# Sums of squares for six block norms: eight chunks summed on TensorE, or added on VectorE first

## The edit

At four norms (after `hy_out`, `mla_out` and both `x_o`) the six early matmuls go. VectorE adds the squares of chunks 2 to 5 to those of chunks 0 and 1, and then 1 to 0, after its work on the third bank and before that on the fourth. TensorE does one matmul on that sum after the fourth bank, ahead of the two for the last chunks. At the two norms after `mix_out`, VectorE adds all eight chunks into one, pair by pair, the last pair after the fourth bank, and TensorE does one matmul; ScalarE takes the squares between its `split_high` instead of after the four of them.

```diff
-        norm_bank = []
-
-        def norm_begun_pe(sq):
-            norm_bank.append(acquire("act"))
-            for c in range(DC - 2):
-                if c % 2 == 0:
-                    TE.wait_ge(S["squares"], S.nth(TE, "squares"))
-                mm(ps[:, norm_bank[0], 0:T], C["ones"], sq[:, c, :], start=(c == 0), stop=False, skip_group_check=True)
-
         def norm_ended_pe(sq):
-            b = norm_bank.pop()
+            b = acquire("act")
+            S.nth(TE, "squares", DC // 2 - 1)
+            TE.wait_ge(S["squares_summed"], S.nth(TE, "squares_summed"))
+            mm(ps[:, b, 0:T], C["ones"], sq[:, 0, :], start=True, stop=False, skip_group_check=True)
             TE.wait_ge(S["squares"], S.nth(TE, "squares"))
             for c in (DC - 2, DC - 1):
                 m = mm(ps[:, b, 0:T], C["ones"], sq[:, c, :], start=False, stop=(c == DC - 1), skip_group_check=True)
             m.then_inc(S["tile_for_act"], 1)
             frees(b, "roots")
 
-        def output_steps_pe(steps, sq):
-            for _ in range(DC // 2 - 1):
-                next(steps)
-            norm_begun_pe(sq)
-            for _ in steps:
-                pass
+        def summed_norm_pe(sq):
+            b = acquire("act")
+            S.nth(TE, "squares", DC // 2)
+            TE.wait_ge(S["squares_summed"], S.nth(TE, "squares_summed"))
+            mm(ps[:, b, 0:T], C["ones"], sq[:, 0, :], start=True, stop=True).then_inc(S["tile_for_act"], 1)
+            frees(b, "roots")
+
+        squares_at = []
+
+        def squares_made(c):
+            squares_at.append(S.nth(SE, "squares", 0))
+
+        def add_squares_dve(sq, c0, last):
+            VE.wait_ge(S["squares"], squares_at.pop(0))
+            if c0 == 0:
+                return
+            VE.tensor_tensor(sq[:, 0:2, :], sq[:, 0:2, :], sq[:, c0:c0 + 2, :], ALU.add).then_inc(S["dve_step"], 1)
+            VE.wait_ge(S["dve_step"], S.nth(VE, "dve_step"))
+            if last:
+                VE.tensor_tensor(sq[:, 0, :], sq[:, 0, :], sq[:, 1, :], ALU.add).then_inc(S["squares_summed"], 1)
+                VE.wait_ge(S["squares_summed"], S.nth(VE, "squares_summed"))
...
# hy_out; mla_out and x_o alike
-            output_steps_pe(split_steps("hy_out", z.h_high, h_low, DC, D, "dve", "residual_in", first="x_split"), zp.sq)
+            for _ in split_steps("hy_out", z.h_high, h_low, DC, D, "dve", "residual_in", first="x_split"):
+                pass
...
                 gated_bank(b, mod_cols(0, 2))
+                if b == 2:
+                    for k in range(3):
+                        add_squares_dve(zp.sq, 2 * k, k == 2)
             x_complete()
...
# cross_pe, after mix_out and one piece of x_k
-            block_norm_pe(z.sq)
+            summed_norm_pe(z.sq)
...
# cross_act
-            for _ in range(4):
+            for c in range(0, DC, 2):
                 split_high()
-            for c in range(0, DC, 2):
                 SE.wait_ge(S["residual_in"], S.nth(SE, "residual_in"))
                 norm_squares(x[:, c:c + 2, :], z.sq[:, c:c + 2, :])
+                squares_made(c)
...
# cross_dve
             for b in range(4):
                 residual_bank(b)
                 split_low()
+                if b > 0:
+                    add_squares_dve(z.sq, 2 * (b - 1), False)
             x_complete()
+            add_squares_dve(z.sq, 6, True)
             split_low()
```

More of the change, by code:

```diff
@@ L640, in block_norm_act @@
                 SE.wait_ge(S["squares"], S.nth(SE, "squares"))
+                if parts == "residual_in" and c < DC - 2:
+                    squares_made(c)
             if parts:
@@ L1892, in mla_pe @@
                 between(g)
-            output_steps_pe(split_steps("mla_out", z.h_high, h_low, DC, D, "dve", "residual_in", first="x_split"), zp.sq)
+            for _ in split_steps("mla_out", z.h_high, h_low, DC, D, "dve", "residual_in", first="x_split"):
+                pass
         def mla_act():
@@ L3382, in cross_pe @@
             values(3)
-            output_steps_pe(split_steps("x_o", z.h_high, h_low, DC, D, "dve", "residual_in", first="x_split"), z.sq)
+            for _ in split_steps("x_o", z.h_high, h_low, DC, D, "dve", "residual_in", first="x_split"):
+                pass
         def mem_tile(L):
@@ L3525, in cross_dve @@
                 residual_bank(b)
+                if b == 2:
+                    for k in range(3):
+                        add_squares_dve(z.sq, 2 * k, k == 2)
             x_complete()
```

## The program it belongs to

```python
def rmsnorm(x, g):
    return x * lax.rsqrt(jnp.mean(x * x, axis=-1, keepdims=True) + EPS) * g

# first_block, two layers (hybrid_mixer, then mla_mixer)
x = x + g1 * y                                             # y ends with hy_w_out, mla_w_out
h = rmsnorm(x, norm_ffn[layer]) * (1.0 + sc2) + sh2
x = x + g2 * peer_ffn(h, ...)
# second_block, twice
h = h + mixed @ w_out[i]
h = h + cross_attention(rmsnorm(h, ln_x[i]), ...)          # ends with x_wo
hn = rmsnorm(h, ln_mlp[i])
h = h + jnp.square(jax.nn.relu(hn @ mlp_w1[i])) @ mlp_w2[i]
```

## Where the time went without the edit

| | before |
|---|---|
| time, median of 3 runs | 3369.7 us (3359.57 to 3377.28) |
| profiled execution: its time, its span | 3361.07 us, 3359.3 us |
| TensorE matmul busy | 3239.5 us (96%), 23252 instructions |
| TensorE weight load busy | 2989.5 us (89%) |
| VectorE busy | 2103.7 us (63%) |
| ScalarE busy | 1764.3 us (53%) |
| GpSimd busy | 689.6 us (21%) |
| chain of waits that ended last, by engine | PE 84%, DVE 7%, ACT 4%, POOL 2%, DMA 2%, issue 2% |

### Profiler output for the unedited kernel

The page is one execution under the profiler, slowest core; times in us unless marked ns, Lnnn a source line. Parts: engine busy times, 40 slices in busy tenths (PEclk is TensorE's granted clock), DMA queues, the critical chain, the costliest instruction groups (busy, mean ns, idle before and its releaser), DMA issues.

```text
span 3359.3 us, 56032 instructions
## 1 busy us (share of the span) xinstructions
PE 3239.5 (96%) x23252; PEld 2989.5 (89%) x23252; DVE 2103.7 (63%) x3159; ACT 1764.3 (53%) x2691; POOL 689.6 (21%) x288
## 2 busy tenths in 40 slices
PE   6999999999999889999999999999999999999999
PEld 6888999998888889999988886989999879899898
DVE  7755956657777557946655556575655456755554
ACT  4534556664454545566654554455455445555462
POOL 0002986650000005976620000002000000020000
PEclk9989999999999999999999999999999999999999
DMA  7533554458887424544456664433434733244355
GB/s 260 173 129 125 184 175 141 144 185 279 277 272 247 164 103 147 184 159 140 145 194 194 197 192 157 151 105 138 170 145 159 192 116 116 95 178 166 119 183 138
DMA packets 265519, 565.82 MB, mean 168 GB/s; under 512 B 15470, under 2 KB 94002, under 8 KB 264498
## 3 DMA queue, kind: packets, MB, share of 16 engines
q1 hardware_dynamic: 265268, 562.25, 50.6%
HBM read 561.16 MB, written 1.05 MB: 167 GB/s over the span
## 4 chain that ended last, share of the span: by engine, by line
PE 84%; DVE 7%; ACT 4%; POOL 2%; DMA 2%; issue 2%; DVEq 0%; SPq 0%; ACTq 0%
PE ps L403 8%; PE ps L405 8%; PE ps L404 8%; PE ps L2103 7%; PE ps L2104 7%; PE ps L2105 7%; PE ps L2187 7%; PE ps L2188 7%; PE ps L2189 7%; PE ps L2153 3%; PE ps L433 3%; POOL uvr_split L2510 2%; DVE ring_split L502 2%; PE ps L435 2%; PE ps L565 1%
## 5 line engine op out<-in xcount | busy, mean ns | idle before, releaser
L2510 POOL TENSOR_TENSOR uvr_split<-uvr,high_split 128x1024 fp32r<-128x1024 f32 x172 | 423.7, 2467 | 1001.1 <-ACT high_split L2234 1001.1
L2105 PE MATMUL ps<-consts_sb_split,uvr_split 128*128 128x256 f32 x2048 | 571.0, 279 | 0.0
L2234 ACT ACTIVATE high_split<-uvr 128x1024 fp32r<-128x1024 f32 x342 | 361.1, 1056 | 230.8 <-PE ps L2189 180.8
L405 PE MATMUL ps<-uvr_split,ring_split 128*128 128x256 f32 x1680 | 470.8, 280 | 0.0
L502 DVE TENSOR_TENSOR ring_split<-big,high_split 128x2048 fp32r<-128x2048 f32 x111 | 253.6, 2285 | 250.6 <-ACT high_split L494 249.9
L502 DVE TENSOR_TENSOR ring_split<-big,hot_split 128x2048 fp32r<-128x2048 f32 (+2 forms) x111 | 250.5, 2257 | 249.6 <-ACT hot_split L494 248.9
L2104 PE MATMUL ps<-ht_split,high_split 128*128 128x256 f32 x1440 | 403.5, 280 | 0.0
L2188 PE MATMUL ps<-uvr_split,hot_split 128*128 128x512 f32 x1024 | 398.5, 389 | 0.0
L2103 PE MATMUL ps<-consts_sb_split,high_split 128*128 128x256 f32 x1376 | 392.8, 285 | 3.0 <-ACT big L551 1.6
L2105 PEld LDWEIGHTS ps<-consts_sb_split,uvr_split 128*128 128x128 f32 x2048 | 385.0, 188 | 0.0
L405 PEld LDWEIGHTS ps<-uvr_split,ring_split 128*128 128x128 f32 x1680 | 316.9, 189 | 0.0
(11 more groups left out here) (499 smaller groups left out, 8601.3 us busy)
## 6 DMA issues: line engine op xcount, KB each, us to landing
uvr<-peer_uv SPq DMA_DIRECT2D x512, 512.0 KB, 3.8
big<-mlp_w SPq DMA_DIRECT2D x32, 2048.0 KB
big<-w_in SPq DMA_DIRECT2D x26, 2048.0 KB
uvr<-mod_w SPq DMA_DIRECT2D x62, 512.0 KB, 6.5
big<-peer_w_q SPq DMA_DIRECT2D x8, 2048.0 KB
big<-hy_w_in SPq DMA_DIRECT2D x6, 2048.0 KB
big<-mod_w SPq DMA_DIRECT2D x18, 512.0 KB, 4.8
big<-mod_w SPq DMA_DIRECT2D x8, 1024.0 KB
```

The costliest lines, as they stand in the source:

```text
L405: m = mm(out, wl, x_high[:, k, :], start=False, stop=en)
L2105: return mm(out, w_low, x_high, start=False, stop=stop, **kw)
L2234: SE.activation(expert_high(L, e), expert(L, e), ACT.Copy).then_inc(S["expert_high"], 1)
L2510: GE.tensor_tensor(expert_low(L, j), expert(L, j), expert_high(L, j).bitcast(F32), ALU.subtract)\
```

## A guess before measuring

TensorE, busy 96% of the span and holding 84% of the chain, was taken as the bound; 12.2 us at four norms and twice 1.5 us after mix_out gave 15 us off 3369.7 us: 3355 us, range 3346 to 3367 us.

## Timing with the edit

New time over old: 0.9949, so faster.

The changed kernel takes 3353.15 us (median of 7 runs, 3346.27 to 3360.05), against 3369.7 us before (7 runs here, with the same median and range as the 3 above); the ratio is 0.9949, with a 95% interval of 0.9930 to 0.9967. The profiled execution took 3346.77 us, its span 3345.0 us against 3359.3 us.

The account below looks back on a forecast made before the run.

Parts of the forecast that it names:

- Four output layers, 3.1 us each, 12.2 us in all: Between third and fourth bank, without the norm's twelve records, TensorE's stream gets back about 3.1 us; four norms give 12.2 us.
- VectorE has room for the additions there: At the second x_o, VectorE's additions end near 3161.5, before the fourth bank ends near 3164.
- the way to a slower kernel that was thought strongest: Additions delay the last residual at four norms, 7.5 us each, giving 3385 us; slower by over 0.5%: 0.04.
- The added matmul falls into a wait: The one added matmul, some 0.45 us, falls while TensorE waits for the last residual and its squares.
- After mix_out TensorE waits for the last addition, 1.5 us saved each: After mix_out, VectorE's sum comes near 3063.8; TensorE waits about 1.2 us, does one matmul, saves about 1.5 us, twice.
- The sum: Four output layers' 12.2 us and twice 1.5 us after mix_out: 15 us of 3369.7 us, just inside half a per cent.

## Afterwards

### Why the prediction was right

The kernel became faster by half a per cent (3353.15 us against 3369.7 us, ratio 0.9949, interval 0.9930 to 0.9967; measured again, 3358.95 us, ratio 0.9964), and 3355 us was forecast. Whether it is faster by more or by less than 0.5%, to which the forecast gave chances of 0.37 and 0.59, these intervals do not decide. The main cause is stream time on TensorE. Plain fp32 matmuls that summed squared chunks over partitions stood between the pieces of a linear layer on the engine that is busy 96% of the span, and 34 of them went, on balance. The six norms gave 15.1 us, in two traces alike (read from how much closer two weight splits of VectorE, the same two in both kernels, came at each norm). With six other matmuls, which wait for nothing, put back in the place of those that went at four of the norms, the gain of these four fell from 11.5 us to 1.15 us, and the kernel took 3369.27 us, 10.3 us more than the changed kernel beside it.

- **Four output layers, 3.1 us each, 12.2 us in all: right in kind, 0.7 us too high.** The forecast took the stretch between two rows of the chain of waits at one site, 3158.40 and 3161.58, less one ordinary step of 0.12 us, and gave the same to all four. They gave 3.07, 3.01, 2.71 and 2.72 us, 11.5 us. Those rows are the last but one matmul of the third bank and the third of the fourth, so four ordinary steps lie between them and 2.7 us is left. TensorE's own timeline has the same: 2.52 us for the six matmuls and 0.19 us more than usual for the next one. The two layers whose residual is made in two steps come near 3.1 us by luck: there TensorE had also waited for the third bank's squares between these matmuls, some 0.3 us more than at the other two, which the prediction did not count.
- **VectorE has room for the additions there: right.** The additions end 2.6 to 2.9 us before the fourth bank releases the last residual. Leaving all additions out changed these four norms by 0.01 us at most. So the way to a slower kernel that was thought strongest, additions that push back the last residual, was not taken.
- **The added matmul falls into a wait: right.** It sits ahead of the last chunks' matmuls, which wait for the last residual and its squares; with it done, TensorE still stood idle for 1.1 to 1.4 us at each of the four.
- **After mix_out TensorE waits for the last addition, 1.5 us saved each: right in kind, too low.** The forecast took the last addition to come 1.2 us after TensorE is ready for it. These norms gave 1.76 and 1.83 us. TensorE sat idle for 0.95 us. Without the additions they gave 3.0 us each, so the wait takes back 1.2 us of every 3.0 us.
- **The sum.** 12.2 + 3.0 us was forecast, 11.5 + 3.6 us came: that the two errors cancel is luck, and so is part of the nearness of 3355 us to the first median, since the two medians of the changed kernel are 5.8 us apart.

Whole times move with TensorE's clock besides. In the first trace of the changed kernel 1.57 us were lost behind the first norm, in a stretch with a mean granted clock of 0.73 to 0.90 that had been 1.00 before; in a second trace of the same kernel the clock there was 1.00 and nothing was lost. By the medians one and the same change gave 16.6 us in one job and 8.0 us in the other. In the second the clock explains part of it: the changed kernel's ten runs had a mean clock of 0.9829 and those of the kernel before 0.9837, and an estimate at equal clock, from a straight line through the times of single runs against their clocks, gives 13.1 us (11.1 to 15.0). For the first job the clocks of the kernel before are not on record. Both intervals of the ratio hold 15.1 us (a ratio of 0.9955).

The Trainium skill, VectorE: DVE Perf Modes, section "The TRN2 errata — SBUF-src ops pay a fixed extra latency per instruction", gives an fp32 addition of two tensors as (N + 151)/0.96, in ns, N being the elements on a partition, and checks it at N = 512 and 2048. By it the pair additions (N = 512) take 691 ns and the last one (N = 256), as an estimate, 424 ns; the trace agrees (0.69 us and 0.42 us). The Trainium skill, FP8 and Floating Point Precision, section "TensorE Precision Notes", says that true fp32 goes through the array in four passes. The trace does not show the passes singly: it has two records for each such matmul, and 2.40 us for six of them back to back, 0.40 us each, against 0.12 us for one on fp32r data of the same shape, 3.4 times as much.

### What to carry to other kernels

A sum over partitions by a matrix of ones can be shortened on a busy TensorE by adding chunks elementwise on VectorE first. It paid where VectorE was idle and the sum was not needed for some microseconds, and there it paid the matmuls' full time; where the last addition is what TensorE then waits for, here for 1.2 us of 3.0 us at a time, it paid less, and leaving the last chunks to TensorE is worth a thought (not tried here). A gain of this size is better read from the distance between the same two instructions in both traces, which recurred to 0.1 us, than from whole times, which moved by over 20 us between runs of one kernel; whether it arrives in the whole time is another question, and is asked of runs at the same clock. Where a stretch of a busy engine is to be priced, its own timeline is read, or the chain with none of its rows left out.

### What the runs showed of the hardware

- The first fp32r matmul behind plain fp32 ones takes 0.31 us to the next start instead of 0.12 us, so a group of plain fp32 matmuls costs 0.2 us beyond its own records.
- The mean granted clock of single runs of the same kernel went from 0.979 to 0.987 on one core alone, and the time with it, from 3382.36 us to 3355.96 us. In the traces there are stretches whose clock falls in one run and not in another; those singled out here cost 1.5 to 1.9 us each. In the 4.00 us in which the clock fell behind the first norm TensorE was busy for 2.14 us, and at the same place of the kernel before, where it did not fall, for 2.29 us.
- In the last linear layer of each of the two MLPs, the distance between pieces differs by 0.1 us between traces of one kernel and the other at a granted clock of 1.00, and adds up to 1.4 us gained in the first layer and 1.5 us lost in the second. The gain was there with the matmuls put back too, and not in the second trace of the changed kernel. The loss recurs in that trace (1.5 us) and in the kernel without additions (1.5 us), and is not there with the matmuls put back. It may thus belong to the change, which would leave 13.6 us of its 15.1 us; five traces do not show it, and the cause stays open.
